# Sample-token units placed by a table of stretches, the gate multiplied ahead of the output norm, and the output projection begun on eight tiles

**Profile.** How to read it: one execution, slowest core, us unless ns; L and a number is a source line. 1 busy time by engine, 2 the same in 40 slices (tenths; PEclk the granted TensorE clock), 3 DMA queues, 4 the chain that set the end, 5 groups by cost and what they waited for, 6 DMA issues and landing times.

```text
span 2178.2 us, 35906 instructions; the slowest of 8 cores (2151.4 to 2178.2 us)
## 1 busy us (share of the span) xinstructions
PE 2028.1 (93%) x13504; PEld 1240.4 (57%) x13572; DVE 901.1 (41%) x1340; ACT 489.1 (22%) x910; POOL 371.8 (17%) x349
## 2 busy tenths in 40 slices
PE   5999999997799989887979999999999999999997
PEld 2454444443355445566756666666666666666666
DVE  5153454267676231334662424242424232323336
ACT  3222310234432101544531120201010101010114
POOL 0000521016223011225664700000000000000000
PEclk9999999999899999987999999999999999999999
DMA  9998629747746796354418492727272727263403
GB/s 226 219 228 253 182 79 151 129 98 165 153 64 107 121 159 137 90 132 128 136 40 164 116 154 34 117 40 116 39 117 40 117 40 107 49 97 59 78 20 158
DMA packets 102983, 253.58 MB, mean 116 GB/s; under 512 B 41904, under 2 KB 49984, under 8 KB 94864
## 3 DMA queue, kind: packets, MB, share of 16 engines
q0 software_dynamic: 29040, 136.39, 40.6%
q1 hardware_dynamic: 73488, 114.84, 17.3%
q10 hardware_dynamic: 288, 0.05, 0.0%
HBM read 349.01 MB, written 38.63 MB: 178 GB/s over the span
## 4 chain that ended last, share of the span: by engine, by line
PE 73%; DMA 9%; DVE 6%; issue 4%; ACT 3%; SPq 3%; POOL 1%; DVEq 0%; ACTq 0%; POOLq 0%; another core or an unknown queue 0%
PE ps L1017 21%; PE ps L1041 21%; PE ps L633 11%; PE ps L641 7%; PE ps L982 5%; PE ps L931 2%; SPq L1986 2%; DMA xs_x<-xo 2%; DMA vscr<-vt_p 2%; DMA xt_y<-xr 2%; DMA xt_x<-xr 2%; PE ps L769 1%; DVE lan_p L1503 1%; DMA Wt_n<-wflat 1%; PE ps L745 1%
## 5 line engine op out<-in xcount | busy, mean ns | idle before, releaser
L1041 PE MATMUL ps<-HT_m,wd_m 128*128 128x348 bf16 (+3 forms) x3072 | 453.7, 310 | 0.3 <-ACT HT_m L1308 0.3
L1017 PE MATMUL ps<-A_n,wu_m 128*128 128x348 bf16 (+1 forms) x3072 | 452.9, 310 | 0.0
L1017 PEld LDWEIGHTS ps<-A_n,wu_m 128*128 128x128 bf16 x3072 | 300.2, 98 | 151.2
L1041 PEld LDWEIGHTS ps<-HT_m,wd_m 128*128 128x128 bf16 x3072 | 299.9, 98 | 151.6 <-issue 0.6
L1702 DVE TENSOR_TENSOR x1T_o<-x1T_o,ps 128x348 f32<-128x348 f32 (+3 forms) x384 | 196.1, 515 | 238.8 <-PE ps L1041 238.8
L633 PE MATMUL ps<-A_n,Wt_n 128*128 128x348 bf16 (+2 forms) x1528 | 271.1, 336 | 5.7 <-ACT koutx_k L1146 3.1
L1308 ACT ACTIVATE HT_m<-rl_o 128x348 bf16<-128x348 f32 (+1 forms) x192 | 94.2, 491 | 744.1 <-DVE rl_o L1682 744.1
L1682 DVE SCALAR_TENSOR_TENSOR rl_o<-ps,rBo_n 128x348 f32<-128x348 f32 (+1 forms) x192 | 99.5, 519 | 349.5 <-PE ps L1017 343.6
L641 PE MATMUL ps<-Wt_n,A_n 128*128 128x512 bf16 (+1 forms) x986 | 228.7, 389 | 7.2 <-DMA Wt_n<-wflat 3.3
L633 PEld LDWEIGHTS ps<-A_n,Wt_n 128*128 128x128 bf16 x1536 | 150.9, 100 | 112.0 <-issue 12.7
L641 PEld LDWEIGHTS ps<-Wt_n,A_n 128*128 128x128 bf16 (+1 forms) x1008 | 97.7, 99 | 126.7 <-issue 20.0
(11 more groups left out here) (247 smaller groups left out, 1913.3 us busy)
## 6 DMA issues: line engine op xcount, KB each, us to landing
wu_m<-wu_flat POOLq DMA_DIRECT2D x16, 2048.0 KB, 17.6
wd_m<-w_down POOLq DMA_DIRECT2D x16, 2048.0 KB, 28.9
Wt_n<-wflat POOLq DMA_DIRECT2D x26, 1024.0 KB, 16.9
xc_n<-xT SPq DMA_DIRECT2D x28, 512.0 KB, 8.1
xs_x<-xT SPq DMA_DIRECT2D x17, 512.0 KB, 10.5
xt_x<-xr POOLq DMA_DIRECT2D x11, 768.0 KB, 18.5
xres_o<-xo SPq DMA_DIRECT2D x16, 520.0 KB, 6.3
wo_o<-wo_flat POOLq DMA_DIRECT2D x8, 1024.0 KB, 12.1
```

The lines of the kernel that those rows point to most:

```text
L1017: ins = e.o.matmul(ps[:, 0:n], lhsT=ub[:, kc, fc * 128:(fc + 1) * 128], rhs=A[:, kc, c0:c0 + n], start=kc == 0, stop=kc == 15)
L1041: ins = e.o.matmul(ps[:, 0:n], lhsT=wd[g % 2][:, fc, dc * 128:(dc + 1) * 128], rhs=HT[g % 2][:, fc, c0:c0 + n], start=f8 == 0, stop=f8 == 7)
```

**Old kernel.**

- time, median of 3 runs: 2173.07 us (2171.28 to 2173.12)
- profiled execution: its time / span of its slowest core: 2179.82 us / 2178.2 us
- spans of the 8 cores: 2151.4 to 2178.2 us
- TensorE (PE) busy: 2028.1 us, 93% of the span
- VectorE (DVE) / ScalarE (ACT) / GpSimd (POOL) busy: 901.1 / 489.1 / 371.8 us
- mean granted TensorE clock, slowest core: 0.970
- chain that ended last, by engine: PE 73%, DMA 9%, DVE 6%, issue 4%, ACT 3%, SPq 3%
- up and down projections (L1017, L1041), PE busy: 452.9 and 453.7 us
- output projection (L982), PE busy, idle before it: 116.5 us, 9.1 us

**Task.**

```python
def layer_output(x, gla_o, gg, att_o, gla_norm_w, att_out_norm_w, w_out, ...):
    gla_part = rmsnorm(gla_o, gla_norm_w) * silu(gg)          # 4 heads x 256, norm per head
    att_part = rmsnorm(att_o.reshape(B, T, 1024), att_out_norm_w)   # norm over all 8 heads
    x = x + concatenate([gla_part, att_part], -1) @ w_out     # 2048 x 2048
    h = rmsnorm(x, ffn_norm_w)
    return x + square(relu(h @ w_up)) @ w_down
# mixer: proj = rmsnorm(x) @ w_in -> GLA q, k, v, gate gg, log-gate; attention q, k, v
# GLA:  S_t = diag(a_t) S_{t-1} + k_t^T v_t,  o_t = q_t S_t   (also for the sample tokens, from a given state)
# attention: dilated windows (128,1), (512,4), (2048,16), ALiBi;
#   prompt tokens over their own keys, sample tokens over cached keys and values
#   gathered by stride: s = q . k_gathered + bias; o = softmax(s) @ v_gathered
```

**Change tried.** The sample ticks are placed by a table: 20 ticks over units 7 to 49, 9 over 49 to 89, 6 over 89 to 111, 21 over 111 to 152. Step `M 2` comes two units earlier. For the GLA output, GpSimd multiplies the raw head output by the gate as soon as its squares are taken (`om`), and VectorE then multiplies by norm and weight straight into `AT` (`on`); the steps of heads 2 and 3 lie at other attention units. ScalarE copies the transposed sample keys ahead of the sample output. The output projection runs the first half (rows 0 to 7) on eight tiles of PSUM instead of six, the sum of squares of the attention output comes after five of them instead of four, and the second half of these eight goes row by row across the tiles, not tile by tile.

```diff
@@ -192,11 +192,21 @@
     out, at = [], [0] * len(sides)
     for i, unit in enumerate(main):
         out += unit
-        for s, (ticks, first, every) in enumerate(sides):
-            while at[s] < len(ticks) and (first + at[s] * every <= i or i == len(main) - 1):
+        for s, (ticks, places) in enumerate(sides):
+            while at[s] < len(ticks) and (places(at[s]) <= i or i == len(main) - 1):
                 out += ticks[at[s]]
                 at[s] += 1
     return out
+
+
+def even(first, every):
+    return lambda n: first + n * every
+
+
+def sample_places(stretches):
+
+    at = [a + (b - a) * n / k for a, b, k in stretches for n in range(k)]
+    return lambda n: at[min(n, len(at) - 1)]
 
 
 def sample_ticks():
@@ -216,6 +226,11 @@
                 done += 1
         ticks.append(t)
     return ticks + [[("sf1",)], [("sf2",)], [("sf3",)]]
+
+
+
+LATE_NORMS = {2: [("nsq", 2)], 4: [("om", 2, 0)], 7: [("om", 2, 1)], 9: [("norm", 2)], 11: [("on", 2, 0)], 12: [("nsq", 3), ("on", 2, 1)],
+              14: [("om", 3, 0)], 17: [("om", 3, 1)], 19: [("norm", 3)], 21: [("on", 3, 0)], 22: [("on", 3, 1)]}
 
 
 def schedule():
@@ -261,7 +276,7 @@
     v1[1] += loads(2)
     one += k0 + k1
     one.append([("ksT",)])
-    st += weave(one, (prep(2), 9, 2.3))
+    st += weave(one, (prep(2), even(9, 2.3)))
 
     two = []
     for c, g in PK_VISITS:
@@ -326,7 +341,7 @@
     m[0] += [("To", 3)]
     m[1] += [("Ao", 3)]
     vo = [[[("vo", c, ti)] for ti in range(9)] for c in range(2)]
-    mv = m[:2] + vo[0][0:2] + [m[2]] + vo[0][2:4] + [m[3]] + vo[0][4:9]
+    mv = m[:3] + vo[0][0:5] + [m[3]] + vo[0][5:9]
     mv += [[("ring", 5), ("S0", 0), ("S0", 1), ("S0", 2)]]
     for f in range(4, 16):
         mv += [m[f], [("S0", f - 1)]]
@@ -334,7 +349,8 @@
             mv.append(vo[1][f // 4 - 1])
     mv += [[("S0", 15), ("Sf",), ("wl", 12)]] + vo[1][3:9]
     two += mv
-    st += [("ring", 7)] + weave(two, (prep(1), 0, 0.82), (prep(0), 64, 0.75), (sample_ticks(), 5, (len(two) - 12) / 53))
+    places = sample_places([(7, 49, 20), (49, 89, 9), (89, 111, 6), (111, len(two) - 8, 21)])
+    st += [("ring", 7)] + weave(two, (prep(1), even(0, 0.82)), (prep(0), even(64, 0.75)), (sample_ticks(), places))
 
     go = [[("go", h, vh, p)] for h in range(4) for vh in range(2) for p in range(3)]
     go[0] += [("wl", 13)]
@@ -345,19 +361,14 @@
         go[15 * pair + 4] += [("sk", 2 * pair + 1)]
         go[15 * pair + 8] += [("samp", 2 * pair)]
         go[min(15 * pair + 9, 23)] += [("samp", 2 * pair + 1)]
-    go[9] += [("nsq", 0)]
-    go[11] += [("norm", 0), ("on", 0, 0), ("on", 0, 1), ("nsq", 1)]
+    go[9] += [("nsq", 0), ("om", 0, 0), ("om", 0, 1)]
+    go[11] += [("norm", 0), ("on", 0, 0), ("on", 0, 1), ("nsq", 1), ("om", 1, 0), ("om", 1, 1)]
     go[13] += [("norm", 1), ("on", 1, 0), ("on", 1, 1)]
     st += [("ring", 8)] + [x for u in go for x in u]
     st += [("ring", 4)]
     for u in range(8 * NB + 3):
         st.append(("at", u))
-        if u in (13, 20):
-            st.append(("nsq", 2 + (u == 20)))
-        if u in (15, 23):
-            st.append(("norm", 2 + (u == 23)))
-        if u in (16, 18, 24, 26):
-            st.append(("on", 2 + (u > 20), u // 2 % 2))
+        st += LATE_NORMS.get(u, [])
     return st
 
 
@@ -985,18 +996,19 @@
     def pe_wout(e):
         units = [(dc, p) for dc in range(16) for p in range(3)]
         PS.ring, PS.i = list(range(8)), 0
-        for n, (dc, p) in enumerate(units[:6]):
-            if n == 4:
+        for n, (dc, p) in enumerate(units[:8]):
+            if n == 5:
                 pe_att_ssq(e)
             PS.take(e, ("wo", dc, p), S["x1"].at(dc, p))
             pe_wout_part(e, dc, p, range(8))
-        for n, (dc, p) in enumerate(units):
-            if n < 6:
-                ins = pe_wout_part(e, dc, p, range(8, 16))
-            else:
-                PS.take(e, ("wo", dc, p), S["x1"].at(dc, p))
-                ins = pe_wout_part(e, dc, p, range(16))
-            ins.then_inc(*S["full"].hit("wo", dc, p))
+        for ac in range(8, 16):
+            for dc, p in units[:8]:
+                ins = pe_wout_part(e, dc, p, [ac])
+                if ac == 15:
+                    ins.then_inc(*S["full"].hit("wo", dc, p))
+        for dc, p in units[8:]:
+            PS.take(e, ("wo", dc, p), S["x1"].at(dc, p))
+            pe_wout_part(e, dc, p, range(16)).then_inc(*S["full"].hit("wo", dc, p))
 
     def pe_ffn_ssq(e):
         e.wait_ge(*S["facc"].at(15))
@@ -1101,7 +1113,7 @@
         for p, (c0, n) in enumerate(PARTS_OWN):
             e.wait_ge(*S["full"].at("hn", h, p))
             if h:
-                e.wait_ge(*S["on"].at(h - 1, 1))
+                e.wait_ge(*S["AT"].at(h - 1, 1))
             e.o.activation(out=sgate[:, c0:c0 + n], in_=PS.f32("hn", h, p)[:, 0:n], func=AF.Ln, scale=1.0 / 256, bias=epsb[:, 0:1]).then_inc(*S["hr"].hit("ln", h, p))
         e.wait_ge(*S["hr"].at("ln", h, 2))
         e.o.activation(out=sgate[:], in_=sgate[:], func=AF.Exp, scale=-0.5).then_inc(*S["hr"].hit(h))
@@ -1253,12 +1265,12 @@
                            func=AF.Copy).then_inc(*S["oh"].hit(h, ti))
         elif kind == "samp":
             h, = k
-            e.wait_ge(*S["full"].at("sO", h))
-            e.o.activation(out=o_h[h % 2][:, :, 1024:1040], in_=PS.f32("sO", h)[:, 0:32].rearrange("p (a b) -> p a b", a=2), func=AF.Copy).then_inc(*S["soc"].hit(h))
             e.wait_ge(*S["full"].at("sT", h))
             if h:
                 e.wait_ge(*S["full"].at("sS", h - 1, 1))
             e.o.activation(out=skhT[:], in_=PS.bf("sT", h)[0:16, 0:512], func=AF.Copy).then_inc(*S["skhT"].hit(h))
+            e.wait_ge(*S["full"].at("sO", h))
+            e.o.activation(out=o_h[h % 2][:, :, 1024:1040], in_=PS.f32("sO", h)[:, 0:32].rearrange("p (a b) -> p a b", a=2), func=AF.Copy).then_inc(*S["soc"].hit(h))
         elif kind == "nsq":
             act_norm_squares(e, *k)
         elif kind == "norm":
@@ -1616,8 +1628,9 @@
         elif kind == "on":
             h, vh = k
             e.wait_ge(*S["hr"].at(h))
-            e.o.scalar_tensor_tensor(out=o_h[h % 2][:, vh, :], in0=o_h[h % 2][:, vh, :], scalar=nw[:, NW_GLA + vh:NW_GLA + vh + 1],
-                                     in1=sgate[:], op0=ALU.mult, op1=ALU.mult).then_inc(*S["on"].hit(h, vh))
+            e.wait_ge(*S["om"].at(h, vh))
+            e.o.scalar_tensor_tensor(out=AT[:, 2 * h + vh, :], in0=o_h[h % 2][:, vh, :], scalar=nw[:, NW_GLA + vh:NW_GLA + vh + 1],
+                                     in1=sgate[:], op0=ALU.mult, op1=ALU.mult).then_inc(*S["AT"].hit(h, vh))
         elif kind == "at":
             u, = k
             if u == 0:
@@ -1842,12 +1855,12 @@
             e.o.tensor_copy(out=Sb[:], in_=Sf[:]).then_inc(*S["Sb0"].hit())
         elif kind == "sk":
             pool_samp(e, *k)
-        elif kind == "on":
+        elif kind == "om":
             h, vh = k
-            e.wait_ge(*S["on"].at(h, vh))
+            e.wait_ge(*S["hr"].at("sq", h, vh))
             for p in range(3):
                 e.wait_ge(*S["gg"].at(h, vh, p))
-            e.o.tensor_mul(out=AT[:, 2 * h + vh, :], in0=AT[:, 2 * h + vh, :], in1=o_h[h % 2][:, vh, :]).then_inc(*S["AT"].hit(h, vh))
+            e.o.tensor_mul(out=o_h[h % 2][:, vh, :], in0=o_h[h % 2][:, vh, :], in1=AT[:, 2 * h + vh, :]).then_inc(*S["om"].hit(h, vh))
         elif kind == "at":
             u, = k
             if u == 0:
```

**Outcome.** Change in run time: -1.0%.

The changed kernel takes 2150.99 us (median of 4 runs, 2147.96 to 2155.74) against 2173.1 us: 22.1 us less, ratio 0.9899 with a 95% interval of 0.9884 to 0.9915. All shares of the time saved lie ahead of the MLP, which takes 933.3 to 933.4 us on every core before and after. Some executions are slower, with half of the chip at a lower clock; all ratios here leave them out.

What follows compares the result with a forecast made beforehand. TensorE was taken to carry the span, stopped by other engines' in-order queues, its clock falling behind gaps. Terms -9 -12 -4 -13 +10 = -28 us, discounted to -24: 2149 us, 8 in 10 between 2135 and 2164.

Steps and rivals of the forecast that it cites:

- The projection: Output projection: 65 matmuls moved ahead of the last scaled attention tile save 10 us, late tiles return 1: 9 us less.
- The norms in attention: Attention: GpSimd's gate multiply no longer waits for VectorE before the masks, 8 of 13.0 us, plus 4 us of clock.
- The part due to the clock: Attention, 950 to 1000 us, ran at a granted clock of 0.78: 4 us expected back.
- The GLA and gate stage: GLA stage: half of a 5.1 us wait and half of a 4.6 us wait go, 4 us less.
- The sample ticks: Units 49 to 89, nine ticks instead of about 14: 10 us of waits and 3 of clock saved; 10 us charged elsewhere.
- The wait of 10.4 us: Largest of five TensorE waits, 19.3 us together, put down to the sample probabilities; 10 us of the 19.3 should end.
- The charge of 3 us for the denser first stretch: First stretch of sample ticks: its greater density was expected to cost 3 us.
- The charge of 7 us: Four more units of 0.5 MB meet the xt loads: 13 us of transfers at 155 GB/s, 7 us charged.
- The way to end slower that the prediction named: Denser ticks saturate DMA in first and last stretch: some +45 us against 35 saved, 2183 us; slower given 0.05.
- The discount from 28 to 24 us: Whole kernel: the summed saving of 28 us cut to 24 because seven other cores wait differently.

**Why the prediction was right, and which of its steps were wrong.**

The forecast was 2149 us (2135 to 2164); the kernel took 2151.0 us, 22.1 us less than before. Two causes carry that, each shown by a run of its own: the norm chain of the GLA heads inside the attention stage (0.9944 of the time of before with that part alone, attention stage 165.5 to 148.6 us) and the projection begun on eight tiles (0.9939 alone, stage 127.2 to 117.2 us). The table of sample ticks alone gave 1.0016 (0.9975 to 1.0057), nothing that can be measured. The three differences, -0.56%, -0.61% and +0.16%, add up to the -1.01% of the whole; their intervals are 0.2 to 0.4 points wide on either side, so that they match to the last digit is chance.

**The projection, 9 us forecast, 9.6 measured: the mechanism right, the size by errors that cancel.** The argument was that everything behind the last scaled attention tile is what counts, and that of 713 matmuls 65 would be done before it, at 0.154 us each, with 1 us given back by late tiles. Here is the work behind the last wait for a tile, before and after (start us, length us, instruction [idle before <-releaser]):

```profile
1138.80 106.35 PE L982 MATMUL ps<-AT_n,wo_o 128*128 128x348 bf16 x713 [0.40 <-DVE AT_n L1638]
```

```profile
1117.55 97.73 PE L993 MATMUL ps<-AT_n,wo_o 128*128 128x348 bf16 x664 [1.63 <-DVE AT_n L1651]
```

It is 8.6 us shorter, with 49 matmuls fewer and not 65: the last wait is for row 13, not row 15. VectorE has the last scaled tile ready at 1118.5 us, 1 us into the matmuls of row 13, so that rows 13 to 15 run on all eight tiles without a stop, and 3 x 8 + 40 x 16 = 664 matmuls are left. The matmuls also run a little closer, 0.147 us each instead of 0.149. The last wait ends 0.8 us earlier in the stage (20.2 us after its start instead of 21.0), where 1 us of loss was charged. TensorE no longer idles after each single matmul, and in the changed kernel the granted clock of the stage is 1.00 instead of 0.96.

**The norms in attention, 12 us forecast, 15.7 measured: right in kind, a quarter too small.** The waits of TensorE for masks from GpSimd fell from 13.0 to 2.6 us on the slowest core, all waits of the stage from 27.7 to 15.8 us. Of the 13.0 us, 8 were forecast to go; 10.4 went. The part due to the clock was put at 4 us; it was 5.4: TensorE's busy time fell from 138.7 to 133.3 us for the same work, at a granted clock of 0.89 before and 0.95 after. The prediction named one mechanism, that the gate multiply on GpSimd no longer waits for VectorE's norm multiply in front of the masks. That is only half of it. With the new order but the old places the stage takes 152.1 us; with the old order but the new places 152.5; with both 148.6. In the old places the norm of a head fell on the units in which the attention head before is divided, squared and copied, and GpSimd's queue stood for it. Here is GpSimd in the kernel before (start us, length us, instruction [idle before <-releaser]):

```profile
985.63 2.17 POOL L1850 TENSOR_TENSOR AT_n<-AT_n,o_h_g 128x1040 bf16<-128x1040 bf16 x1 [5.08 <-DVE o_h_g L1619]
987.76 1.60 POOL L1377 TENSOR_TENSOR ptl_a<-et_a,amask_a 128x512 bf16<-128x512 f32 x1
989.35 4.36 POOL L1736 TENSOR_SCALAR AT_n<-attf_a,nw_c 128x1024 bf16<-128x1024 f32 x1
993.68 2.17 POOL L1850 TENSOR_TENSOR AT_n<-AT_n,o_h_g 128x1040 bf16<-128x1040 bf16 x1
995.82 2.71 POOL L1377 TENSOR_TENSOR ptl_a<-et_a,amask_a 128x512 bf16<-128x512 f32 x2
```

It stands 5.08 us for VectorE with masks queued behind, and then 4.36 + 2.17 us of other work separate two groups of masks; TensorE waited 4.40 us for the mask at 987.76 and 2.16 us for those at 995.82. Putting the multiply where its input is long ready, or taking VectorE's result out of GpSimd's input, both remove that 5 us stand: with the new order alone GpSimd doesn't stand for VectorE there at all, with the new places alone for 1.43 us.

**The GLA and gate stage, 4 us gain forecast, 1.5 us loss measured: wrong.** The step that failed was to take half of two waits as gone, without naming what holds them: 5.1 us for the transposed sample keys and 4.6 us for the bf16 GLA state. The second stayed at 4.7 us. GpSimd's multiply is not in the chain that ends it. In the kernel before, VectorE's norm multiplies wait for ScalarE and hold back VectorE's part of the gates. ScalarE's gate activation, with its table load of 1.28 us, waits for that part, and the copy of the state comes behind them, at 922.15 us:

```profile
917.06 2.52 DVE L1619 SCALAR_TENSOR_TENSOR o_h_g<-o_h_g,nw_c,sgate_g 128x1040 f32<-128x1040 f32 x2 [5.83 <-ACT sgate_g L1107]
920.07 1.28 ACT L1241 ACT_TABLE_LOAD   x1 [3.12 <-DVE gt_g L1601]
922.69 0.22 PE L693 MATMUL ps<-xa_r,gv_g 128*128 128x128 bf16 x1 [4.55 <-ACT Sb_r L1246]
```

The new order even lengthens VectorE's part. Here are two norm multiplies of VectorE before; then the two of the same head after, beside GpSimd's gate multiplies of the next head, which now run at the same time; and last the next pair after, when GpSimd is idle:

```profile
907.86 2.52 DVE L1619 SCALAR_TENSOR_TENSOR o_h_g<-o_h_g,nw_c,sgate_g 128x1040 f32<-128x1040 f32 x2 [4.59 <-ACT sgate_g L1107]
```

```profile
902.89 4.42 DVE L1632 SCALAR_TENSOR_TENSOR AT_n<-o_h_g,nw_c,sgate_g 128x1040 bf16<-128x1040 f32 x2 [4.66 <-ACT sgate_g L1119]
904.00 5.32 POOL L1863 TENSOR_TENSOR o_h_g<-o_h_g,AT_n 128x1040 f32<-128x1040 f32 x2 [8.10 <-ACT sqb_n L1110]
914.06 2.52 DVE L1632 SCALAR_TENSOR_TENSOR AT_n<-o_h_g,nw_c,sgate_g 128x1040 bf16<-128x1040 f32 x2 [5.90 <-ACT sgate_g L1119]
```

The other output, bf16 and not f32, is not the reason, since the pair at 914.06 us writes it too. One multiply takes 1.30 us, the longest 3.20 us: in the profiles of the kernels with the new order every core has one of 3.20 us. ScalarE's reciprocal roots of two heads, which lay 9.2 us apart, lie 11.2 us apart after.

The stage took 87.5 to 88.2 us on the mean of the cores in the runs with the old order and 89.7 to 90.2 us in those with the new one. The Trainium skill, GPSIMD Engine Reference, Specifications, says that GpSimd shares its SBUF interfaces with VectorE and contends with VectorE instructions that have two SBUF inputs; the pair at 2.52 us alone and 4.42 us beside GpSimd's multiplies agrees with that. Of the other wait, 5.1 us for the transposed sample keys, the earlier copy on ScalarE took 0.8 us (4.3 us left).

**The sample ticks, 13 us gain and 10 us charge forecast, about 11 gained and 10 lost: the small net was right, but both mechanisms were partly wrong.** The prediction took 10 us of waits for sample probabilities in the crowded middle as removed. With the table alone the first M step did come about 11 us sooner, but those waits were not gone: in the changed kernel 25.9 us of them remain, where the kernel before had 28.2 us and the one with only the projection changed 23.5 us. The wait of 10.4 us in particular, counted as one for the sample probabilities, was mostly for something else. VectorE and TensorE in the kernel before (start us, length us, instruction [idle before <-releaser]):

```profile
531.32 3.20 DVE L1503 TENSOR_TENSOR_SCAN lan_p<-lan_p 128x1024 f32<-128x1024 f32 x1 [2.61 <-ACT lan_p L1167]
536.37 4.11 DVE L1439 TENSOR_SCALAR hxB_p<-xc_n,nw_c 128x1024 bf16<-128x1024 f32 x2
540.40 1.21 DVE L1407 TENSOR_TENSOR prod_t<-Kt_u,Qb_u 128x1024 f32<-128x1024 bf16 x1
543.83 0.35 PE L682 MATMUL ps<-p_c,Vt_u 128*128 128x1 bf16 x8 [10.42 <-ACT p_c L1180]
```

VectorE first waits for ScalarE, takes the running sum of the GLA log-gates and prepares activations; it reaches the sample unit only at 540.40 us, 7 us into TensorE's wait. In the changed kernel VectorE does its sample unit ahead of this place, and TensorE stands here for 8.28 us all the same, now for the keys that VectorE scales behind the same sum:

```profile
545.07 5.80 PE L644 MATMUL ps<-A_n,Wt_n 128*128 128x512 bf16 x16 [8.28 <-DVE khT_p L1530]
```

The waits for these keys at the projection's matmuls rose from 2.3 to 9.9 us. The charge of 3 us for the denser first stretch was nearer: from 270 to 500 us the waits for probabilities rose from 8.9 to 13.6 us. The charge of 7 us was put on loads of the preceding tokens' tiles (xt) delayed by four more units; it was three more, and the waits for xt fell, from 8.7 us to 3.5 (4.4 with only the projection changed). What was late were the gathers of cached keys: with the table alone, behind the first M step, those of one buffer landed 31.4 us after issue instead of 12.4, and TensorE waited 8.0 and 3.9 us for the probabilities behind them. The way to end slower that the prediction named, with every M step waiting 2 to 3 us for xt and some +45 us, had the late gathers right and their size wrong: the M stretch grew by 9 to 10 us. With four of the sample ticks moved up among the own keys and queries, that stretch fell from 174.6 to 158.5 us, and the one before grew by 14.9 us. The sum of the two stretches is 840.6 to 842.3 us in three distributions of the same 48 gathers, one profiled execution each. Why it stays there was not isolated; that VectorE's queue limits the one place and the gathers the other is argued from the waits above.

The discount from 28 to 24 us, for other cores that wait differently, was a guess. It covered the 4 us that the gate stage didn't give. That the forecast came within 2 us of the time is luck in that sense: attention gave 3.7 us more than its term, the gate stage 5.5 us less, and the terms of the sample ticks nearly cancelled for other reasons than the ones given.

**What to carry to other kernels.**

In an in-order queue, look for an instruction that stands for another engine while work that the bottleneck needs is queued behind it; reorder the arithmetic so that this instruction needs only what is long ready, or move it to where its input already is, and expect the two cures to overlap rather than to add. Where inputs of a sum arrive one by one, keep as many accumulators open as there is room for (eight tiles of PSUM here) and go through them input by input, so that each arrival feeds a row of matmuls. Before pricing a wait, look at what the engine that ends it did meanwhile: a wait put down to the last arrival may have another piece of work behind it that is nearly as late. And before spreading side work differently, measure two distributions by stage, since the gain of one stage may return as the loss of the next, as it did here.

**What the runs showed of the hardware that was not expected.**

- A stretch of short waits cost TensorE more than their sum: in attention 11.9 us of waits less brought 5.4 us of busy time as well, with the granted clock at 0.95 instead of 0.89; in the projection 2.5 us (116.6 to 114.1), at 1.00 instead of 0.96. At 1131.52 us, after the waits in the projection before, one 348-column matmul took 0.45 us; the first of them took 0.31.
- Two VectorE multiplies of 128x1040 with two SBUF inputs took 2.52 us when GpSimd was idle and 4.42 us while GpSimd multiplied tiles of the same size; nearly all of the difference fell on the second, 3.20 us instead of 1.30.
- A 256 KB gather of cached keys took 12.4 us from issue to landing around the first M steps (median of two), and 31.4 us with more sample units there (median of three); over the whole stretch of M steps the medians of the same buffer were 12.3 and 16.4 us, and 7.9 us with the fewest units.
